# Down products of 512 tokens: the order of TensorE's last three rows

**Profiler page.** How to read it: one execution, slowest core, us unless ns; L and a number is a source line. 1 busy time by engine, 2 the same in 40 slices (tenths; PEclk the granted TensorE clock), 3 DMA queues, 4 the chain that set the end, 5 groups by cost and what they waited for, 6 DMA issues and landing times.

```text
span 2383.4 us, 34160 instructions
## 1 busy us (share of the span) xinstructions
PE 2237.7 (94%) x14150; PEld 1744.4 (73%) x14150; DVE 1517.8 (64%) x2460; ACT 1101.4 (46%) x1866; POOL 124.0 (5%) x171
## 2 busy tenths in 40 slices
PE   7988899999999999988999988989999999779999
PEld 5754467888886777776899853347888887669888
DVE  6477447565556477877677235655666576996665
ACT  5456634232235466655455345644332234545553
POOL 0000000000000000000010002200200201000210
PEclk9989899999999999999999999999999999989999
DMA  9253553444435554443654223442444435544553
GB/s 299 74 215 114 198 210 115 156 157 130 152 137 189 169 179 159 157 160 129 193 177 153 93 71 117 161 163 85 159 157 149 159 115 195 205 147 138 198 191 124
DMA packets 180747, 372.39 MB, mean 156 GB/s; under 512 B 7664, under 2 KB 108272, under 8 KB 167280
## 3 DMA queue, kind: packets, MB, share of 16 engines
q1 hardware_dynamic: 180592, 370.21, 45.0%
HBM read 339.74 MB, written 30.44 MB: 155 GB/s over the span
## 4 chain that ended last, share of the span: by engine, by line
PE 75%; DVE 15%; ACT 6%; issue 2%; SPq 1%; DMA 1%; POOL 0%; DVEq 0%; ACTq 0%; POOLq 0%
PE ps L169 74%; DVE sb_R L206 6%; DVE sb_R L242 2%; ACT sb_R L262 2%; SPq L273 1%; PE ps L185 1%; DVE sb_H L206 1%; DVE sb_WP L206 1%; DVE sb_R L239 1%; DVE sb_X L223 1%; ACT L255 1%; ACT sb_slot L268 1%; ACT sb_R L268 0%; DVE sb_R L223 0%; ACT sb_RS L262 0%
## 5 line engine op out<-in xcount | busy, mean ns | idle before, releaser
L169 PE MATMUL ps<-sb_HP,sb_WP 128*128 128x512 f32 (+1 forms) x5200 | 1068.6, 366 | 12.1 <-DVE sb_HP L206 5.4
L169 PEld LDWEIGHTS ps<-sb_HP,sb_WP 128*128 128x128 f32 x5200 | 882.9, 189 | 181.5 <-issue 13.1
L206 DVE TENSOR_TENSOR sb_WP<-sb_slot,sb_WP 128x1024 fp32r<-128x1024 f32 x380 | 465.2, 1230 | 506.3 <-ACT sb_WP L268 505.7
L268 ACT ACTIVATE sb_WP<-sb_slot 128x1024 fp32r<-128x1024 f32 x380 | 398.6, 1056 | 670.3 <-PE ps L169 652.3
L169 PE MATMUL ps<-sb_XP,sb_WP 128*128 128x512 f32 (+1 forms) x2720 | 497.0, 345 | 2.2 <-DVE sb_XP L206 0.9
L169 PEld LDWEIGHTS ps<-sb_XP,sb_WP 128*128 128x128 f32 x2720 | 431.3, 189 | 67.3 <-DVE sb_XP L206 2.4
L206 DVE TENSOR_TENSOR sb_R<-sb_R 128x256 f32<-128x256 f32 (+5 forms) x401 | 193.5, 517 | 10.5 <-ACT sb_R L262 6.9
L169 PE MATMUL ps<-sb_R 128*32 128x64 f32 (+7 forms) x1768 | 159.1, 298 | 27.6 <-issue 7.4
L169 PEld LDWEIGHTS ps<-sb_R 128*32 128x32 f32 (+3 forms) x1768 | 112.0, 161 | 66.5 <-issue 35.7
L262 ACT ACTIVATE sb_R<-sb_R 128x512 f32<-128x512 f32 (+5 forms) x165 | 98.7, 600 | 120.3 <-DVE sb_R L206 78.1
L262 ACT ACTIVATE sb_R<-ps 128x512 f32<-128x512 f32 (+1 forms) x154 | 79.9, 559 | 89.4 <-PE ps L169 84.9
(11 more groups left out here) (160 smaller groups left out, 1895.6 us busy)
## 6 DMA issues: line engine op xcount, KB each, us to landing
sb_slot<-mlp_w SPq DMA_DIRECT2D x32, 2048.0 KB, 8.9
sb_slot<-mod_w SPq DMA_DIRECT2D x12, 2048.0 KB, 7.5
sb_R<-ada_w SPq DMA_DIRECT2D x12, 2048.0 KB, 7.7
sb_slot<-ada_w SPq DMA_DIRECT2D x24, 1024.0 KB, 4.9
sb_slot<-ffn_w_gate SPq DMA_DIRECT2D x22, 1024.0 KB, 5.5
sb_slot<-ffn_w_up SPq DMA_DIRECT2D x22, 1024.0 KB, 8.0
sb_slot<-ffn_w_down SPq DMA_DIRECT2D x9, 2048.0 KB, 8.0
sb_slot<-odd_w_in SPq DMA_DIRECT2D x32, 512.0 KB, 7.2
```

Source lines behind the costliest of these rows:

```text
L169: return self.e.matmul(out, w, x, start=start, stop=stop, skip_group_check=True)
L206: return BLANK if self.e is None else self.e.tensor_tensor(out, a, b, op)
L268: return self.e.activation(out, a, ACT.Copy) if scale is None else self.e.activation(out, a, ACT.Copy, scale=scale)
```

**Old kernel.**

- time, median of 3: 2382.4 us (2380.07 to 2389.55)
- profiled execution, its own time: 2385.2 us
- span of the profiled execution: 2383.4 us
- TensorE matmul busy: 2237.7 us (94%)
- VectorE busy: 1517.8 us (64%)
- ScalarE busy: 1101.4 us (46%)
- chain that ended last: TensorE, VectorE, ScalarE: 75%, 15%, 6%
- mean granted TensorE clock: 0.978

**Task.**

```
def _swiglu(h, w_gate, w_up, w_down):                # first block, width 2816
    return (jax.nn.silu(h @ w_gate) * (h @ w_up)) @ w_down

x = x + mod_l[:, 5] * squared_relu_mlp(h_l, mlp_w1[l], mlp_w2[l])     # second block, width 4096
```

**Patch.**

`Down.pe` takes the last three rows by `last_rows_pe` also for products of 512 tokens (`T`). There TensorE waits for the pieces and inputs of all three rows, then does the three rows for output tile 0, then for tile 1, and so on. Each tile's "sum" signal comes after its own nine matmuls. The "used" and "xused" signals of all three rows are the "sum" of the last tile. Rows and pieces are the same; nothing else is edited. In a first part the iterator of pieces holds more than three, so three are drawn.

```diff
@@ last_rows_pe
             for k, y in zip(rows, ys):
                 w = [z[:, 128 * t:128 * t + 128] for z in p.wp(y % 4)]
-                i = pe.mm2(p.ps[t], w, p.xp2(k % len(self.bufs)), False, k == self.kt - 1)
+                if self.wide:
+                    i = pe.mm2(p.ps[t], w, p.xp2(k % len(self.bufs)), False, k == self.kt - 1)
+                else:
+                    i = pe.mm3(self.at(t), w, self.bufs[k % len(self.bufs)], False, k == self.kt - 1)
             i.then_inc(*pe.sig("sum", c, t, bank=t))
@@ pe
-        for k in range(self.kt - 3 if self.wide else self.kt):
+        tail = self.wide or self.n == T
+        for k in range(self.kt - 3 if tail else self.kt):
...
-        if self.wide:
-            self.last_rows_pe(pe, list(pieces))
+        if tail:
+            self.last_rows_pe(pe, [next(pieces) for _ in range(3)])
```

**Forecast.** TensorE was taken to bound the kernel at the ends of four products; +7.6, about +6.5, -1.0 and -0.5 us sum to +12.6 (2395), and +2 for the clock gives 2397 us, range 2390 to 2402.

**Outcome.** The edit cost 0.76% of the run time.

The changed kernel took 2403.91 us (median of 4 runs, 2398.88 to 2404.75) against 2383.57 us for the kernel before in the same comparison. The ratio is 1.0076, with a 95% interval of 1.0061 to 1.0092: slower by 18.1 us (2382.4 x 0.0076), between 14.5 and 21.9. The two medians themselves are 20.3 us apart, which is inside this interval. The profiled execution took 2398.88 us, its span is 2397.1 us.

The account below looks back on a forecast made before the run.

Parts of the forecast that it names:

- That the finished tiles wouldn't be emptied in the first parts: Ends of the first feed-forward's and second block's first MLP's first parts: VectorE, in order, waits for a piece before emptying tiles.
- The lengths of the two gaps: Idle TensorE after the two first parts: +7.6 us in the second block's first MLP, about +6.5 in the first feed-forward.
- The gains in the last parts: Ends of the two last parts: no pieces ahead, VectorE empties tiles as they finish, -1.0 and -0.5 us.
- The clock: After the two idle gaps: lowered granted TensorE clock may cost 1 to 2 us each, counted as +2.
- The sum: Whole kernel: gaps and gains make +12.6 us, or 2395; with +2 for the clock 2397 us.
- The way to "not slower": First parts: both conversions get buffers before the last tile, no gaps open, 2381 us; within 0.5% had chance 0.26.

**Why the prediction was right, and which term was too small.**

The main cause of the measured loss is idle TensorE at the ends of the two first parts, 6.71 and 8.15 us, with 3.4 us more from the lowered clock right behind; the changed kernel took 1.0076 times the time before. TensorE stood because its next product found no emptied output tile: VectorE and ScalarE were held, in program order, at a weight conversion whose buffer came free only with the last tile. With the order by tile in the first parts alone the kernel lost just as much (1.0076), and with the order by tile kept everywhere and the tiles emptied ahead of the last two weight conversions it lost nothing (0.9991, 0.9982 to 1.0001).

- *That the finished tiles wouldn't be emptied in the first parts.* Right. ScalarE and VectorE work through their instructions in order, and the conversion ahead in that order needs a buffer that is released only by the last tile. At the end of the second of the two first parts VectorE stood for 13.83 us while tiles were ready. The Trainium skill states in "PSUM — Partial Sum Buffer", section "Engine vs sequencer instructions", that the queues of these engines are strict FIFO; the trace agrees by that wait of 13.83 us.
- *The lengths of the two gaps.* Right. Forecast were +7.6 and about +6.5 us from the chain copy, subtraction, preparation, second subtraction, preparation, first tile. For the longer gap the terms as they stand add up to 7.8 us, where 7.9 was written; the tenth changes nothing. Measured were 8.15 - 0.33 = 7.8 and 6.71, and the changed kernel's chain has the same instructions in the same order. With only two rows by tile, so that one conversion less stands in the way, the gaps were 4.30 and 5.76 us, as the same chain gives.
- *The gains in the last parts.* Forecast were -1.0 and -0.5 us. Gaps and clock of the changed kernel make 14.5 + 3.4 = 17.9 us and the two stretches show +16.4, which leaves about -1.5 for the last parts. That is a difference, not a measurement of them; with the order by tile in the last parts alone the kernel took 2382.42 us, ratio 0.9997 (0.9987 to 1.0006), which holds such a gain but doesn't show it. Taken off in the same way, gaps and clock leave -0.7 to -1.8 us in the four kernels with the order by tile in the last parts, and +0.3 in the one that has it in the first parts only; single executions with a scatter of a microsecond, they speak for a gain of about the forecast size, and that -1.5 is met to the tenth is luck. That it had to be small was right: before, most of the residual's 6.36 us already ran beside TensorE's last row.
- *The clock.* That idle gaps would lower it was right, and the size was too small: 1 to 2 us were allowed for each gap, +2 was counted for both, the least of it, and it came to 1.6 and 1.8, together 3.4. In both places TensorE restarted at 0.50, the lower of its two levels (1.2 GHz), and was back at 1.00 (2.4 GHz) within four microseconds. The Trainium skill, in "TensorE: Matmul & The Clock Gate", section "What's actually happening", calls the throttled state the default, which activity releases; the trace agrees, in that the clock fell while TensorE stood idle and was 0.50 in the windows that follow, and stayed at 1.00 in the same places when the tiles were emptied first.
- *The sum.* 2397 us were forecast, from +12.6 and +2; the two stretches of the kernel that hold the four products show +16.4, and the ratio +18.1 with an interval from 14.5 to 21.9. On the 2382.4 us that the forecast started from, +18.1 is 2400.5 us, inside the stated range of 2390 to 2402; the median of the changed kernel's own runs, 2403.91 us, lies just above it, beside 2383.57 for the kernel before. Of the 3.5 us between forecast and ratio, the clock explains 1.4 and the gaps 0.4; the 1.7 us between stretches and ratio can't be put to one place: they lie within the interval.
- *The way to "not slower".* It was that the gaps don't open because the conversions get their buffers before the last tile, which would have left the small gains and 2381 us. It didn't come. With the tiles emptied ahead of the last two conversions the kernel came close to that time by another way, 2382.12 us, with the buffers as late as ever.

**What to carry to other kernels.**

When tiles are to finish one by one, see which instruction stands in front of the one that empties them on its engine: in the first parts here an early "done" signal was worth nothing to an engine that stood, in order, before something released at the end. Changing the order of one engine's work can mean moving its partners' work as well; here emptying the tiles ahead of two conversions turned 1.0076 into 0.9991. And before a tail is shortened, count how much of it sticks out: of 6.36 us of residual work only about 1.6 did.

**What the hardware showed that was not expected.**

A shorter idle gap cost more by the clock than a longer one. After 6.71 and 8.15 us of idle time, in the changed kernel, the clock was 0.50 for the first two microseconds and 0.69 and 0.62 for the next two; within the gaps themselves the granted clock averaged 0.73 and 0.79, so it had fallen before the restart. After 4.30 and 5.76 us, in the kernel with only the last two rows by tile, it averaged 0.91 and 0.89 within the gaps, and then 0.50, 0.50 and 0.53, and 0.50, 0.50 and 0.77, in the windows behind. Of the 4.8 us of idle time that two rows in place of three saved, 2.4 us went back to the clock (5.8 us lost in place of 3.4). With 1.00 and 0.50 as its only levels, these means say that 3.6 and 3.4 us at half clock lay within the longer gaps and only 0.8 and 1.3 us within the shorter ones, while with what lay behind each gap the half clock lasted 6.8 to 6.9 us at all four places. The drop was as long but began nearer to the restart, and so more of it fell on work. That is what four gaps show, each in one execution, not a law of the gap's length.
